# Three of 16 index heads added by VectorE in fp32 instead of by TensorE

## The edit

Heads 5, 9 and 13 are no longer summed by TensorE. ScalarE still copies their logits through ReLU, but into three bf16 tiles that only they use, in a part of an existing buffer that was free in these phases. Once the sum of the other 13 heads is copied to the fp32 scores, VectorE adds the three heads to it one after the other, each with one instruction (tile times the token's fp32 weight, plus the scores). Bisection and causal masking now wait for the third of these. The three bf16 tiles of the other heads are numbered without the three heads. The three steps A leave the merged list with their assumed cost, so the steps around them are interleaved a little differently; the new steps AV stand right after step A of head 15 with cost 0.

```diff
+LATE_HEADS = (5, 9, 13)
@@ index_scores
             for h in range(16):
                 if h < 14:
                     yield cost, ("L", tb, ch, h + 2)
-                yield cost, ("A", tb, ch, h)
+                if h not in LATE_HEADS:
+                    yield cost, ("A", tb, ch, h)
+            for h in LATE_HEADS:
+                yield 0.0, ("AV", tb, ch, h)
@@ tiles
+        late = {h: bmT_t[:, 512 * i:512 * (i + 1)] for i, h in enumerate(LATE_HEADS, 1)}
@@ GpSimd, causal mask
-                            e.wait_ge(*a_score.at(tb, tb // 4))
+                            e.wait_ge(*v_score.at(tb, tb // 4, LATE_HEADS[-1]))
@@ ScalarE, step L
-                        if nl >= 3:
-                            e.wait_ge(*t_acc.at(nl - 3))
-                        e.activation(out=rts[nl % 3][:, 0:cw], in_=PS[n % 3][:, 0:cw], func=AF.Relu).then_inc(*a_ring.up(n))
+                        if h in LATE_HEADS:
+                            if CHUNK[tb, ch]:
+                                e.wait_ge(*v_score.at(*CHUNKS[CHUNK[tb, ch] - 1], h))
+                            dst = late[h]
+                        else:
+                            ns = SUMMED[tb, ch, h]
+                            if ns >= 3:
+                                e.wait_ge(*t_acc.at(*HEADS[ns - 3]))
+                            dst = rts[ns % 3]
+                        e.activation(out=dst[:, 0:cw], in_=PS[n % 3][:, 0:cw], func=AF.Relu).then_inc(*a_ring.up(n))
@@ VectorE, new step
+                    elif s[0] == "AV":
+                        tb, ch, h = s[1:]
+                        sa, slot, c0 = block_of(tb)
+                        cw = min(512, 128 * (tb + 1) - 512 * ch)
+                        part = sa[:, ch * 512:ch * 512 + cw]
+                        if h == LATE_HEADS[0]:
+                            e.wait_ge(*a_score.at(tb, ch))
+                        else:
+                            e.wait_ge(*v_score.at(tb, ch, LATE_HEADS[LATE_HEADS.index(h) - 1]))
+                            e.wait_ge(*a_ring.at(RING[p, "L", tb, ch, h]))
+                        e.scalar_tensor_tensor(out=part, in0=late[h][:, 0:cw], scalar=wtok[:, tb, h:h + 1], in1=part, op0=ALU.mult,
+                                               op1=ALU.add).then_inc(*v_score.up(tb, ch, h))
@@ TensorE, step A
-                        e.matmul(out=acc[:, 0:cw], lhsT=dgs[0 if tb < 8 else 1][:, h, :], rhs=rts[nl % 3][:, 0:cw], start=(h == 0),
-                                 stop=(h == 15)).then_inc(*t_acc.up(nl))
+                        e.matmul(out=acc[:, 0:cw], lhsT=dgs[0 if tb < 8 else 1][:, h, :], rhs=rts[ns % 3][:, 0:cw], start=(h == 0),
+                                 stop=(h == 15)).then_inc(*t_acc.up(tb, ch, h))
```

More of the change, by code:

```diff
@@ L223 @@
             RING[(_p,) + _s] = len(RING)
-LOGIT = {}
+SUMMED = {}
 CHUNK = {}
@@ L227 @@
     for _p, _s in ORDER[_ph]:
-        if _s[0] == "L":
-            LOGIT[_s[1:]] = len(LOGIT)
+        if _s[0] == "A":
+            SUMMED[_s[1:]] = len(SUMMED)
         if _s[0] == "A" and _s[3] == 0:
@@ L232 @@
 CHUNKS = list(CHUNK)
+HEADS = list(SUMMED)
 BANK = {}
@@ L394, in build_nc @@
         a_score = Sem("a_score")
+        v_score = Sem("v_score")
         v_mod = Sem("v_mod")
@@ L412, in build_nc @@
         sems = [d_const, d_c, *d_ada, *d_x, *d_w, *d_qs, *d_qi, *d_ys, *d_yr, *d_gada, d_gb, *d_wo[0], *d_wo[1], *d_xo, *d_out,
-                t_mod, t_x, t_proj, t_ring, t_acc, t_pv, t_out, a_mod, a_x, a_proj, a_sq, a_ring, a_rs, a_score,
+                t_mod, t_x, t_proj, t_ring, t_acc, t_pv, t_out, a_mod, a_x, a_proj, a_sq, a_ring, a_rs, a_score, v_score,
                 v_mod, v_ada, v_x, v_norm, v_proj, v_dg, v_top, v_mask, v_gate, v_pm, v_y, v_out, v_gated, p_const, p_cast, p_top, p_wo]
@@ L525, in sp @@
                 if ph == 9:
-                    e.wait_ge(*t_acc.at(639))
+                    e.wait_ge(*t_acc.at(*HEADS[-1]))
                     for tb in (7, 8):
@@ L759, in act @@
                         tb, ch, h = s[1:]
-                        n, nl = RING[p, "L", tb, ch, h], LOGIT[tb, ch, h]
+                        n = RING[p, "L", tb, ch, h]
                         cw = min(512, 128 * (tb + 1) - 512 * ch)
                         e.wait_ge(*t_ring.at(n))
-                        if nl >= 3:
-                            e.wait_ge(*t_acc.at(nl - 3))
-                        e.activation(out=rts[nl % 3][:, 0:cw], in_=PS[n % 3][:, 0:cw], func=AF.Relu).then_inc(*a_ring.up(n))
+                        if h in LATE_HEADS:
[8 more added lines that the diff above has]
+                        e.activation(out=dst[:, 0:cw], in_=PS[n % 3][:, 0:cw], func=AF.Relu).then_inc(*a_ring.up(n))
                     elif s[0] == "A" and s[3] == 15:
@@ L769, in act @@
                         cw = min(512, 128 * (tb + 1) - 512 * ch)
-                        e.wait_ge(*t_acc.at(LOGIT[tb, ch, 15]))
+                        e.wait_ge(*t_acc.at(tb, ch, 15))
                         if p >= 2:
@@ L893, in build_dg @@
                     old = tb - 1 if tb < 8 else tb + 1
-                    e.wait_ge(*t_acc.at(LOGIT[old, old // 4, 15]))
+                    e.wait_ge(*t_acc.at(old, old // 4, 15))
                 e.tensor_tensor(out=dgs[slot], in0=ident_bf.unsqueeze(1).to_broadcast([128, 16, 128]),
@@ L1238, in pe @@
                         cw = min(512, 128 * (tb + 1) - 512 * ch)
-                        nl = LOGIT[tb, ch, h]
+                        ns = SUMMED[tb, ch, h]
                         if h == 0:
```

## The program it belongs to

```python
# L = 2048 tokens, 16 index heads, IDX_DIM = 64; k_idx is shared by the heads
logits = jnp.einsum('bqhd,bsd->bqhs', qic, k_idx).astype(jnp.float32) * IDX_DIM ** -0.5
score = jnp.einsum('bqh,bqhs->bqs', wc.astype(jnp.float32), jax.nn.relu(logits)) * IDX_HEADS ** -0.5
score = jnp.where(causal[None], score, NEG_INF)
_, sel = lax.top_k(score, top_k)          # top_k = 256
```

## Baseline

| | before |
|---|---|
| median of three runs | 2259.95 us |
| profiled execution, its own time | 2255.76 us |
| its span, slowest core | 2254.2 us |
| TensorE matmul busy | 1971.2 us, 87% |
| VectorE busy | 1205.3 us, 53% |
| ScalarE busy | 1233.5 us, 55% |
| sums (A), 640 matmuls, busy | 215.7 us, 347 ns each |
| ReLU copies (L), 640, busy | 319.6 us, 537 ns each |
| chain that ended last | TensorE 71%, ScalarE 10%, VectorE 6% |

### Its profile

How to read it: one execution, slowest core, us unless ns; L and a number is a source line. 1 busy time by engine, 2 the same in 40 slices (tenths; PEclk the granted TensorE clock), 3 DMA queues, 4 the chain that set the end, 5 groups by cost and what they waited for, 6 DMA issues and landing times.

```text
span 2254.2 us, 52878 instructions; the slowest of 8 cores (2244.1 to 2254.2 us)
## 1 busy us (share of the span) xinstructions
PE 1971.2 (87%) x17956; PEld 1260.3 (56%) x17956; DVE 1205.3 (53%) x2337; ACT 1233.5 (55%) x2700; POOL 212.8 (9%) x217
## 2 busy tenths in 40 slices
PE   0068979999898988999999988999999999889999
PEld 0045445656475655647475666576577677654444
DVE  5665021354646746575665648456557455555433
ACT  0137127587777767676767755668656655542000
POOL 0010211001001000000101010110101111330000
PEclk9979989999999999999999999999999999999999
DMA  9984422211102021111202021333333221575544
GB/s 288 332 255 145 122 71 71 48 43 28 48 25 71 25 46 48 46 37 37 52 25 66 26 49 39 102 109 91 108 111 89 76 58 40 157 205 158 159 151 144
DMA packets 255410, 214.13 MB, mean 95 GB/s; under 512 B 27441, under 2 KB 220337, under 8 KB 253105
## 3 DMA queue, kind: packets, MB, share of 16 engines
q1 hardware_dynamic: 241330, 189.77, 30.6%
q10 hardware_dynamic: 13824, 20.98, 2.5%
HBM read 185.55 MB, written 25.17 MB: 93 GB/s over the span
## 4 chain that ended last, share of the span: by engine, by line
PE 71%; ACT 10%; issue 7%; DVE 6%; DMA 3%; SPq 2%; ACTq 0%; DVEq 0%; POOL 0%; POOLq 0%
PE ps L1173 18%; PE ps L1177 16%; PE ps L1153 9%; PE ps L1234 5%; PE ps L1096 5%; PE ps L1193 5%; PE ps L1245 4%; PE ps L1224 4%; ACT P L728 4%; DMA hT<-w_ada 2%; ACT M L765 2%; PE ps L1201 2%; ACT sd L683 1%; DVE RP L835 1%; DVE P L989 1%
## 5 line engine op out<-in xcount | busy, mean ns | idle before, releaser
L728 ACT ACTIVATE P<-ps,small 128x128 bf16<-128x128 f32 (+2 forms) x1088 | 453.7, 479 | 265.4 <-PE ps L1193 154.8
L1173 PE MATMUL ps<-W,hT 128*128 128x128 bf16 x8192 | 497.7, 220 | 0.0
L1177 PE MATMUL ps<-hT,W 128*128 128x512 bf16 x2048 | 483.3, 382 | 2.5 <-DVE RP L944 2.3
L1173 PEld LDWEIGHTS ps<-W,hT 128*128 128x128 bf16 x8192 | 472.3, 98 | 13.9 <-issue 3.2
L765 ACT ACTIVATE M<-ps 128x512 bf16<-128x512 f32 (+3 forms) x640 | 319.6, 537 | 146.5 <-PE ps L1234 128.6
L588 POOL CAST W<-stg 128x1024 bf16<-128x1024 f32 (+1 forms) x150 | 167.9, 1145 | 1620.0 <-PE ps L1173 758.4
L1177 PEld LDWEIGHTS ps<-hT,W 128*128 128x128 bf16 x2048 | 195.6, 98 | 216.6 <-issue 11.0
L1021 DVE TENSOR_SCALAR_CACHE_REDUCE M<-RI,small 128x384 uint8<-128x384 f32 (+7 forms) x196 | 282.4, 1473 | 0.3
L1224 PE MATMUL ps<-RP,P 128*128 128x129 bf16 x2176 | 228.6, 220 | 48.8 <-DVE P L989 28.8
L989 DVE TENSOR_TENSOR P<-P,mask 128x512 bf16<-128x512 bf16 (+1 forms) x320 | 205.1, 660 | 120.2 <-ACT P L728 118.0
L1234 PE MATMUL ps<-RI 128*128 128x512 bf16 (+3 forms) x640 | 215.2, 348 | 26.8 <-ACT P L728 11.2
(11 more groups left out here) (126 smaller groups left out, 1927.7 us busy)
## 6 DMA issues: line engine op xcount, KB each, us to landing
stg<-w_in SPq DMA_DIRECT2D x144, 512.0 KB, 5.3
hT<-w_ada SPq DMA_DIRECT2D x32, 1024.0 KB, 23.9
M<-w_ada SPq DMA_DIRECT2D x64, 256.0 KB, 2.7
bmT<-x SPq DMA_DIRECT2D x42, 256.0 KB, 3.4
RI<-x SPq DMA_DIRECT2D x10, 1024.0 KB, 18.1
stg<-w_out SPq DMA_DIRECT2D x16, 512.0 KB, 6.5
M<-w_out SPq DMA_DIRECT2D x16, 512.0 KB, 7.7
M<-x SPq DMA_DIRECT2D x22, 256.0 KB, 3.5
```

Of the source, the lines that this page charges most:

```text
L728: ins = e.activation(out=Pt[k % 4][:, lo:hi], in_=PS[n % 3][:, lo:hi], func=AF.Exp, bias=biasc[:, bcol:bcol + 1], scale=1.0)
L1173: ins = e.matmul(out=bank[:, b * 128:(b + 1) * 128], lhsT=hT[:, dh, tb * 128:(tb + 1) * 128], rhs=W[r][:, dh, :], start=(dh == 0), stop=(d ...
L1177: ins = e.matmul(out=bank, lhsT=W[r][:, dh, :], rhs=hT[:, dh, i * 512:(i + 1) * 512], start=(dh == 0), stop=(dh == 15))
```

## Forecast, written ahead of the run

TensorE was taken to bound the kernel in phases 0 to 7. From 2260 us, 21.6 us for the sums and 2 us of idle time came off and 9 us of losses were added: 2245 us, range 2236 to 2261.

## On the chip

The kernel now needs 1.1% more time.

The change makes the kernel slower: 2286.03 us in the median against 2261.89 us for the kernel before beside it, ratio 1.011 with a 95% interval of 1.0086 to 1.0133. The profiled execution took 2284.82 us against 2255.76 before. The windows and waits are read on core 3, whose mean granted clock was 0.98 or above in every profile.

A forecast was written before the change was run, and what follows sets the result against it.

The forecast's parts named there:

- TensorE bounds the kernel.: In phases 0 to 7 TensorE is busy 86 to 95% of each 100 us; its few idle times end mostly with ReLU copies.
- The saving of 21.6 us for 120 sums: TensorE's stream: 84 full-width sums at 0.21 us give 17.6 us, 36 narrow ones about 4 us.
- part of what is removed turns into waits for ReLU: ScalarE stays at 16 ReLUs of 537 ns in a row against a shorter TensorE stream; counted within 9 us of losses.
- The idle time before the sums, put 2 us lower: Of TensorE's 21.7 us idle before the sums, perhaps 2 us goes, as three heads in 16 skip the ReLU hand-over.
- The additions, put at 83 us of VectorE: 120 multiply-adds on VectorE, scaled from 797 ns each: about 83 us over 1000 us, with 30 to 70% free.
- The losses, put at 9 us: Bursts delay norm scalings, attention outputs and the PSUM banks they free; with lost bisection work and ReLU waits, 9 us.
- VectorE held "by wait and burst": In each of 40 chunks VectorE is held 3 us by the wait for the sum's copy and the burst.
- the ready work lost during the wait: In-order VectorE loses ready bisection work while waiting for the copy of the sum; counted within 9 us of losses.
- The case against, 2262 us,: Strongest way to no gain: 0.6 us per chunk falls on TensorE, 24 us, nothing saved on waits; about 2262 us.

## Afterwards

### Why the prediction was wrong

It forecast 2245 us, faster with a chance of 0.69, and the kernel took 2286.03 us. The main cause of the slowdown is the time that VectorE spends in the 120 additions, in bursts between steps that TensorE waits for: with the additions alone left out the kernel took 2257.39 us, level with the kernel before (ratio 1.0003), against 2284.82 us with them, both profiled. In place of the forecast 21.6 + 2 us of saving and 9 us of loss stand no saving and about 24 us of loss. Two terms failed: the loss was put at well under half, and the 120 sums taken from TensorE brought almost nothing, as what they left turned into waits for ScalarE. In what follows phases 1 to 7 are those with projections, attention, threshold search and index scores at once, read on core 3: 903 us before, 925 after.

- **"TensorE bounds the kernel."** True as a share of busy time (826.79 of 903 us in phases 1 to 7), but it doesn't follow that what leaves TensorE leaves the time. With the additions left out TensorE was busy 14.2 us less in these phases than before and idle 16.2 us more. In phase 0, with no attention and no bisection beside the scores, the sums did pay, 98 to 94 us. The prediction also took TensorE's idle times to end mostly with a ReLU copy: these ended 32 of its 70 us of waits, and the exponentials of the attention scores 24. The Trainium skill's "Perfetto Trace Analysis", section "Optimization Strategies", says to optimize the engines that block the critical path when the matmul engine is idle waiting for them. This case agrees in part: TensorE was idle for 76 us before the change, and 33.4 us less work on ScalarE, with neither sums nor additions for the three heads, brought 6 to 8 us.
- **The saving of 21.6 us for 120 sums.** The 0.21 us per sum was rightly read as spacing. The Trainium skill's "VectorE: DVE Perf Modes", section on the TRN2 errata, gives a matmul max(60, 6 + columns) cycles, which is 216 ns at 512 columns; the spacing in the trace agrees. But a sum filled time in which TensorE would otherwise have waited for ScalarE. With every other step in its old order and neither sums nor additions, phases 1 to 7 gained 9 us (3 to 6 on three other cores) where their sums make about 19: busy 19.3 us less, idle 10.3 us more, 7.6 of it waits for ScalarE. The prediction named this ("part of what is removed turns into waits for ReLU") and priced it within its 9 us of losses; with the order of the change these waits alone grew by 11.3 us, from 67.7 to 79.0.
- **The re-merged list.** The prediction had no term for it. Leaving the three sums out of the merge moved the steps around them: without additions these phases took 905 us in the new order and 894 in the old, 11 us (6 to 9 on three other cores), and with additions 925 and 919.
- **The idle time before the sums, put 2 us lower.** It grew, from 18.3 to 26.9 us in phases 1 to 7, and was already 26.3 us without additions. Shortening the three heads' ReLU copies to one column, 33.4 us less on ScalarE, gave 8 us but left 75.7 of 79.0 us of waits for ScalarE, so its pace holds TensorE in part; which other steps make the new waits was not isolated.
- **The additions, put at 83 us of VectorE.** Right: 85.8 us.
- **The losses, put at 9 us.** The mechanism, additions that delay what frees PSUM banks, was right, and the size off. With additions against without, phases 1 to 7 are 20 us longer (20 to 25 over four cores), and TensorE's waits for VectorE's norm scaling and attention output went from 5.5 to 24.3 us, while its waits for ScalarE stayed (79.0 and 79.2 us). The 43% of these phases in which VectorE was free before were an average. Beside the bisection, whose comparisons take up to 2.3 us each, a burst of 2.4 us or more lands straight before steps that free PSUM banks.
- **VectorE held "by wait and burst", and the ready work lost during the wait.** It is the burst: with the wait kept and one addition of one column behind it phases 1 to 7 took 904 us, with neither wait nor additions 905. With all additions moved behind head 2 of the next chunk they took 913. So 8 us come with the work in either place and 12 more with its place right behind the wait (8 to 11 and 10 to 15 over four cores).
- **The case against, 2262 us,** put the delay at 24 us, near what was measured, though the wait has no part in it; it was still 24 us too low, since it kept the full 21.6 us of saving.

Open: of the 30 us that core 3 lost, 4 were won in phase 0 and 22 lost in phases 1 to 7. About 3 lie ahead of phase 0 and 9 behind phase 7, where no additions are made. That last part took 921 us before and 931 after, but from core to core it took 918 to 922 us before, 923 to 931 after and 919 to 928 without additions, so no cause can be read from it. Not run were the three additions spread singly over the steps, or a third PSUM bank for the projections, which would tell how much of the loss the form of the burst makes.

### What to carry to other kernels

A step removed from the busiest engine shortened this kernel only where that engine ran into the next step without a wait; remove such a step and put nothing in its place first, and see what that gives, before paying for it on another engine. Free time of an in-order engine, averaged over a phase, doesn't price work put there: look at what stands right behind the new work in its order, and whether the busiest engine's buffers hang on it. When steps are merged by assumed costs, taking some out rearranges the others, so the old order is a run of its own.

### What the runs showed of the hardware

Most of the 512-column additions on VectorE took 0.74 to 0.75 us. In one burst that nothing stretched, and then in GpSimd's timeline beside the burst at 988 us:

```profile
962.86 0.74 DVE L1030 SCALAR_TENSOR_TENSOR RI<-bmT,RI 128x512 f32<-128x512 bf16 x1
963.77 0.75 DVE L1030 SCALAR_TENSOR_TENSOR RI<-bmT,RI 128x512 f32<-128x512 bf16 x1 [0.17 <-DVE RI L1030]
964.70 0.75 DVE L1030 SCALAR_TENSOR_TENSOR RI<-bmT,RI 128x512 f32<-128x512 bf16 x1 [0.17 <-DVE RI L1030]
```

```profile
987.74 2.48 POOL L595 CAST W<-stg 128x1024 bf16<-128x1024 f32 x2 [13.92 <-PE ps L1203]
```

The two additions at 988 us that ran beside these two casts of weights took 0.95 and 1.27 us, and the third, behind them, 0.75. It is so throughout core 3: each of the ten additions of 0.92 to 1.48 us overlapped a cast on GpSimd, and the 74 others took 0.75 us at most. That is why the mean is 798 ns. Between dependent additions VectorE paused 0.17 us, so a burst of three lasts 2.6 us and not 3 x 0.75.
